# Hybrid mixer and expert layer: the first projections read x before it is normalised, and head 0 gets its decay row from TensorE

### What is the reference?

```python
h = concat(meta_tokens, x)                      # 16 + 256 tokens, D_MODEL = 2048
n = rms(h) * norm_mix_w                         # rms: h * rsqrt(mean(h*h) + eps), one factor for each token
proj = n @ w_in                                 # z, xbc, dt, qkv, gate, a, b, merge gates
dt = softplus(dt_raw + ssd_dt_bias)             # SSD mixer, 32 heads
q, k, v = split(silu(causal_conv4(qkv)))        # gated DeltaNet, 16 heads of 128
g = -exp(gdn_A_log) * softplus(a_raw + gdn_dt_bias); beta = sigmoid(b_raw)
g_cs = cumsum(g) in each chunk                  # decay exponents of each head
lm = strict_lower((k*beta) @ k.T * exp(g_cs_i - g_cs_j)); tinv = inv(lm + I)   # chunked delta rule, state passed on
h += (sig(g_ssd) * (y_ssd @ w_ssd) + sig(g_gdn) * (y_gdn @ w_gdn)) @ w_out
h += peer(rms(h) * norm_ffn_w)                  # product-key routing, 8 heads x 16 experts a token, gathered rows
out = rms(h) * final_norm_w
```

### What was edited?

The units rates, q, k and v of head 0 take `xT`, which is x times the norm's weights but without the token's factor; VectorE applies the factor when it takes their sums out of PSUM. The norm's weights are loaded ahead of x, and the rest of the constants behind the first two weight slots. VectorE and not ScalarE multiplies x by the norm's weights, and normalises x in four pieces between other work, for the units that come later. The matmul that sums the squares now stands between the second and third quarter of rates. Head 0's decay row is spread to all partitions by a matmul with a one-hot stationary operand (`of_head0`), VectorE takes it from PSUM, and the read back from memory is left out for head 0. The turns of `rows` stand between the quarters of k and v, the sums of head 0's norms stand ahead of the rest of v, and the memsets for head 0 move from VectorE to GpSimd. The order of the units is made explicit: q's quarters, then k's and v's, with q turned one quarter into k.

```diff
...
@@ -98,9 +98,9 @@
 S_CONVS_AT = (0, 1, 2, 3, 4)
 G_SILU_AT, G_SUMS_AT, G_ROOTS_AT = 13, 14, 14
 
+FIRST = (("rates", 0), ("q", 0), ("k", 0), ("v", 0))
 weave(("WWWW",), unit("rates", 0), [])
-weave(("N" * KT,), [], unit("q", 0))
-weave(("W" * 8,), unit("k", 0) + unit("v", 0), [])
+weave(("N" * KT + "WWWWWWWW",), unit("k", 0) + unit("v", 0), unit("q", 0))
 G_STARTS, S_STARTS = [], []
 
 
...
@@ -261,9 +261,11 @@
 
         col_gcs, col_ngcs, col_te, col_dt, col_eg = (take(NC, 64) for _ in range(5))
         col_beta, col_nbeta, col_nbeg = (take(NC, 16) for _ in range(3))
-        o_all, o_gate, z_all, y_all, h_own = (take(KT, OWN) for _ in range(5))
+        h_own, s_row = take(KT, OWN), take(SSD_HEADS, OWN)
+        first_at = top[0]
+        o_all, o_gate, z_all, y_all = (take(KT, OWN) for _ in range(4))
         mix = take(2, KT, OWN)
-        s_row, s_start, s_near = (take(SSD_HEADS, OWN) for _ in range(3))
+        s_start, s_near = take(SSD_HEADS, OWN), take(SSD_HEADS, OWN)
 
         raw_at = top[0]
...
@@ -292,10 +294,11 @@
         c_own = take(OWN)
         XC = take(NC, R * SSD_HD)
 
-        x_sq = take(KT, L, at=n_at)
-        xT = take(KT, L, at=head_at)
+        x_sq = take(KT, L, at=head_at)
+        xT = take(KT, L, at=first_at)
         x_rn = take(L)
         rates = take(L)
+        assert top[0] <= raw_at
         rows = take(18, TC, at=group_at - 512)
 
         branch = take(2, KT, OWN, at=head_at)
...
@@ -412,11 +417,15 @@
 
         @block.sync
         def _(sp):
+            w_at, w_n = CONST["w_mix"]
+            sp.dma_start(const[:, w_at:w_at + w_n], const_d[:, w_at:w_at + w_n]).then_inc(X_IN[0], 16)
             for part in range(4):
                 ks = slice(part * QT, (part + 1) * QT)
                 sp.dma_start(xT[:, ks, :], xT_d[:, ks, :]).then_inc(X_IN[part], 16)
-            sp.dma_start(const[:, :], const_d).then_inc(K["const_in"], 16)
             for half in range(N_QUARTERS // 2):
+                if half == 2:
+                    for cols in (slice(0, w_at), slice(w_at + w_n, N_CONST)):
+                        sp.dma_start(const[:, cols], const_d[:, cols]).then_inc(K["const_in"], 16)
                 if half >= RING:
 
                     for q in (2 * (half - RING), 2 * (half - RING) + 1):
...
@@ -462,11 +471,14 @@
 
                         pe.wait_ge(K["wide_in"], COUNT[BEFORE[u]])
                     if kind == "rates":
+                        pe.wait_ge(K["weighed"], part + 1)
+                    elif (kind, n) == ("k", 1):
                         pe.wait_ge(K["normed"], part + 1)
 
                     pe.wait_ge(W_IN[half % RING], 16 * (half // RING + 1))
                 kk, at = part * QT + k, (q % 2) * QW + k * P
-                last = columns(out[:, 0:L], ring[:, half % RING, at:at + P], n_all[:, kk, :], start=(kk == 0),
+                tokens = xT if UNITS[u] in FIRST else n_all
+                last = columns(out[:, 0:L], ring[:, half % RING, at:at + P], tokens[:, kk, :], start=(kk == 0),
                                stop=(kk == KT - 1))
                 if k == QT - 1:
                     last.then_inc(K["quarter_done"], 1)
@@ -490,7 +502,11 @@
                 half = q // 2
                 pe.wait_ge(W_IN[half % RING], 16 * (half // RING + 1))
                 held, out, width = held_of.get(kind, n_own), PA[BANK[u]], WIDTH[kind]
+                if (kind, n) == ("gate", 0) and part == 0:
+                    pe.wait_ge(K["normed"], 4)
                 tokens = held[:, part, :] if held is not n_own else held[:, part, BACK - width:]
+                if UNITS[u] in FIRST:
+                    tokens = xT[:, part, L - BACK:]
                 cols = width * QW // P
                 early = u in EARLY
                 to = EARLY.index(u) * P if early else 0
...
@@ -686,24 +702,37 @@
                 fill(20)
 
 
-            pe.wait_ge(K["const_in"], 16)
+            stream(2)
+            pe.wait_ge(K["const_in"], 32)
             pe.wait_ge(K["sq_added"], 5)
             mm(m[0][:, 0:L], ones, x_sq[:, 0, :], start=True, stop=True).then_inc(K["norm_ss"], 1)
-            stream(G_STARTS[0] - 4)
-
-
-            for n, (src, key, value) in enumerate(((5, "csum", NC), (6, "row_exps", 7), (7, "sp_part", 11),
-                                                   (8, "row_exps", 7), (9, "beta_rows", 1))):
-                pe.wait_ge(K[key], value)
-                if n >= 2:
-                    pe.wait_ge(K["colcp"], n - 1)
+
+            def turn_rows(n, src):
+
                 for c in range(NC):
-                    last = tr(m[1 + n % 2][:, c * 64:(c + 1) * 64],
+                    last = tr(m[COL_BANK[n]][:, c * 64:(c + 1) * 64],
                               rows[0:64, src, c * Q:(c + 1) * Q], ident[0:64, 0:64])
                 last.then_inc(K["colps"], 1)
 
+            stream(ENDS[UNIT_NO["q", 0]] + 1)
+            pe.wait_ge(K["cleared"], 2)
+            pe.wait_ge(K["csum"], NC)
+            columns(m[3][:, 0:TC], of_head0[0:64, :], rows[0:64, 5, :]).then_inc(K["colps"], 1)
+            pe.wait_ge(K["norm_std"], 2)
+            turn_rows(0, 5)
+            pe.wait_ge(K["sp_part"], 11)
+            turn_rows(1, 7)
+            stream(ENDS[UNIT_NO["k", 0]] - 1)
+            pe.wait_ge(K["row_exps"], 7)
+            turn_rows(2, 6)
+            turn_rows(3, 8)
+            items(ITEMS[ENDS[UNIT_NO["k", 0]] + 1] + 2)
+            pe.wait_ge(K["beta_rows"], 1)
+            pe.wait_ge(K["colcp"], 1)
+            turn_rows(4, 9)
+            pe.wait_ge(K["eg_done"], 3)
+            norm_sums(0)
             stream(G_STARTS[0])
-            norm_sums(0)
             for h in range(GDN_HEADS):
                 mixer_g(h)
 
...
@@ -847,9 +876,13 @@
             def take_out(u):
 
                 kind, n = UNITS[u]
+                if IS_WIDE[u] and UNITS[u] in FIRST:
+                    return
                 act.wait_ge(K["quarter_done"], ENDS[u])
                 if IS_WIDE[u]:
-                    out = {"rates": rates, "v": kv_raw[:, 0, TAPS - 1:], "k": kv_raw[:, 1, TAPS - 1:],
+                    if COUNT[u] == 4:
+                        act.wait_ge(K["wide_in"], 3)
+                    out = {"v": kv_raw[:, 0, TAPS - 1:], "k": kv_raw[:, 1, TAPS - 1:],
                            "B": bx_raw[:, 0, TAPS - 1:], "x": bx_raw[:, 1 + n % XB, TAPS - 1:]}[kind]
                     nc.scalar.copy(out, PA[BANK[u]][:, 0:L]).then_inc(K["wide_in"], 1)
                 else:
@@ -870,43 +903,25 @@
                 done[0] = max(done[0], upto)
 
             for part in range(4):
-                act.wait_ge(X_IN[part], 16)
+                act.wait_ge(X_IN[part], 32 if part == 0 else 16)
                 ks = slice(part * QT, (part + 1) * QT)
                 A(x_sq[:, ks, :], xT[:, ks, :], ACT.Square).then_inc(K["norm_sq"], 1)
-            act.wait_ge(K["const_in"], 16)
-
-            def weigh(part):
-
-                for k in range(part * QT, (part + 1) * QT):
-                    last = A(xT[:, k, :], xT[:, k, :], ACT.Copy, scale=C["w_mix"][:, k:k + 1])
-                last.then_inc(K["weighed"], 1)
+            act.wait_ge(K["const_in"], 32)
 
             A(x_rn[:, 0:1], C["eps"], ACT.Sqrt).then_inc(K["norm_std"], 1)
-
-            act.wait_ge(K["norm_sq"], 4)
-            weigh(0)
-            weigh(1)
             act.wait_ge(K["norm_ss"], 1)
             act.wait_ge(K["norm_std"], 1)
             A(x_rn, m[0][:, 0:L], ACT.Sqrt, bias=C["eps"], scale=1.0 / D_MODEL).then_inc(K["norm_std"], 1)
-            weigh(2)
-            weigh(3)
-            stream(4)
-
-
-            act.wait_ge(K["sp_part"], 1)
-            A(rows[0:64, 1, 0:L], rows[0:64, 0, 0:L], ACT.Abs).then_inc(K["sp_act"], 1)
+
+
             act.wait_ge(K["sp_act"], 1)
             A(rows[0:64, 2, 0:L], rows[0:64, 1, 0:L], ACT.Exp, scale=-1.0).then_inc(K["sp_act"], 1)
             A(C["alog"][0:64, :], C["alog"][0:64, :], ACT.Exp).then_inc(K["sp_act"], 1)
-            stream(8)
             act.wait_ge(K["sp_part"], 2)
             A(rows[0:64, 4, 0:L], rows[0:64, 3, 0:L], ACT.Ln).then_inc(K["sp_act"], 1)
-            act.wait_ge(K["zeroed"], 1)
-            act.wait_ge(K["wide_in"], 1)
-            A(rows[0:16, 9, PAD:TC], rates[64:80, :], ACT.Sigmoid).then_inc(K["beta_rows"], 1)
-            stream(16)
-
+            A(EG[:, 0:1], C["eps"], ACT.Exp).then_inc(K["eg_done"], 1)
+
+            stream(ENDS[UNIT_NO["q", 0]])
             act.wait_ge(K["csum"], NC)
             act.wait_ge(K["sp_part"], 12)
             for c in range(NC):
...
@@ -939,33 +952,42 @@
                 act.wait_ge(K["kq_ss"], h + 1)
                 A(kq_rn, m[3][:, 0:L + OWN], ACT.Sqrt, bias=C["eps"]).then_inc(K["kq_root"], 1)
 
-            activate_kq(0)
-            stream(G_STARTS[0])
-            norm_roots(0)
-            act.wait_ge(K["colcp"], 8)
 
             def exponentials_g(h):
 
-                act.wait_ge(K["rows_in"], 16 * (h + 1))
+                gcs = g_row
+                if h:
```

(183 more changed lines are left out.)

### Where does the old version spend its time?

The page is one execution under the profiler, slowest core; times in us unless marked ns, Lnnn a source line. Parts: engine busy times, 40 slices in busy tenths (PEclk is TensorE's granted clock), DMA queues, the critical chain, the costliest instruction groups (busy, mean ns, idle before and its releaser), DMA issues.

```text
span 1077.8 us, 28351 instructions; the slowest of 8 cores (1071.0 to 1077.8 us)
## 1 busy us (share of the span) xinstructions
PE 925.3 (86%) x12365; PEld 617.7 (57%) x12365; DVE 466.5 (43%) x1209; ACT 280.2 (26%) x668; POOL 160.5 (15%) x234
## 2 busy tenths in 40 slices
PE   1889999999999999999999999998677658665665
PEld 0557777777777777777766576768435432222221
DVE  5255554555545545455442343323101455434333
ACT  5333333343333333333310311303101001000001
POOL 0031112222201122222010000000000034332310
PEclk9989999999999999999999999999656665555555
DMA  9977767977799776997776459797999989999997
GB/s 281 343 151 223 233 201 222 308 231 220 223 276 287 217 206 209 323 256 236 252 246 214 123 183 324 242 303 256 340 327 339 325 270 340 343 340 330 342 341 249
DMA packets 69659, 287.55 MB, mean 267 GB/s; under 512 B 7968, under 2 KB 8032, under 8 KB 61216
## 3 DMA queue, kind: packets, MB, share of 16 engines
q1 hardware_dynamic: 58896, 214.46, 61.5%
q0 software_dynamic: 10464, 71.05, 21.6%
q10 hardware_dynamic: 176, 0.23, 0.1%
HBM read 285.34 MB, written 0.36 MB: 265 GB/s over the span
## 4 chain that ended last, share of the span: by engine, by line
PE 65%; DMA 26%; DVE 4%; issue 2%; ACT 2%; SPq 0%; POOL 0%; POOLq 0%; DVEq 0%; ACTq 0%
PE ps_low L445 20%; PE ps_high L445 20%; DMA ring<-up,arena 15%; DMA ring<-w_stream 10%; PE ps_low L499 10%; PE ps_high L452 4%; PE ps_low L452 1%; DMA arena<-const 1%; PE ps_low L827 1%; PE ps_low L527 1%; PE ps_low L601 1%; DVE arena L1369 1%; PE ps_low L608 1%; PE ps_low L639 1%; PE ps_high L820 1%
## 5 line engine op out<-in xcount | busy, mean ns | idle before, releaser
L445 PE MATMUL ps_high<-arena,ring 128*64 128x272 f32 x1728 | 233.1, 398 | 5.3 <-DVE arena L1159 5.3
L499 PE MATMUL ps_low<-ring,arena 128*32 128x128 f32 (+1 forms) x4032 | 189.1, 313 | 34.9 <-DMA ring<-w_stream 30.9
L445 PE MATMUL ps_low<-arena,ring 128*64 128x272 f32 x1664 | 213.0, 400 | 0.0
L499 PEld LDWEIGHTS ps_low<-ring,arena 128*32 128x32 f32 (+1 forms) x4032 | 131.5, 122 | 77.1 <-DMA ring<-w_stream 36.4
L445 PEld LDWEIGHTS ps_high<-arena,ring 128*64 128x64 f32 x1728 | 127.0, 138 | 50.2 <-DVE arena L1159 6.1
L445 PEld LDWEIGHTS ps_low<-arena,ring 128*64 128x64 f32 x1664 | 121.3, 139 | 54.1 <-issue 6.4
L1665 DVE SCALAR_TENSOR_TENSOR arena<-arena,ps_high 128x2048 f32<-128x2048 f32 x32 | 73.2, 2288 | 102.2 <-PE ps_high L820 102.2
L827 PE MATMUL ps_low<-ring,arena 128*32 128x512 f32 x256 | 61.9, 1058 | 55.7 <-DMA ring<-up,arena 45.3
L1207 DVE SCALAR_TENSOR_TENSOR arena<-arena 128x272 f32<-128x272 f32 (+1 forms) x216 | 92.0, 453 | 3.8
L1743 POOL DMA_INDIRECT arena<-down,arena x32 | 30.1, 941 | 403.2 <-DVE arena L1626 317.2
L820 PEld LDWEIGHTS ps_high<-hf_hl,token_of 64*128 64x128 f32 x128 | 37.0, 318 | 64.0 <-issue 38.3
(11 more groups left out here) (271 smaller groups left out, 1049.4 us busy)
## 6 DMA issues: line engine op xcount, KB each, us to landing
ring<-w_stream SPq DMA_DIRECT2D x402, 512.0 KB, 8.6
arena<-gcs_scratch POOLq DMA_DIRECT2D x16, 192.0 KB, 7.3
arena<-xT SPq DMA_DIRECT2D x4, 544.0 KB, 8.7
arena<-const SPq DMA_DIRECT2D x1, 1024.0 KB, 13.9
arena<-gcs_scratch POOLq DMA_DIRECT2D x1, 512.0 KB, 17.3
arena<-down,arena POOLq DMA_INDIRECT x32, 33.0
ring<-up,arena POOLq DMA_INDIRECT x32, 34.2
arena<-xT POOLq DMA_DIRECT2D x1, 256.0 KB, 10.5
```

The costliest lines, as they stand in the source:

```text
L445: last = mm(out[g, :], lhsT[:, g], rhs, start=start, stop=stop)
L499: last = mm(out[j * width:(j + 1) * width, to:to + cols], tokens, ring[:, half % RING, at:at + cols], start=start, stop=(part == KT - 1 or ...
```

### How fast was the old version?

| what | value |
|---|---|
| median of 3 runs | 1080.95 us (1080.19 to 1082.76) |
| profiled execution, its own time | 1079.62 us |
| its span on the slowest core | 1077.8 us (cores: 1071.0 to 1077.8) |
| TensorE matmuls busy | 925.3 us, 86% of the span |
| VectorE busy | 466.5 us, 43% |
| ScalarE busy | 280.2 us, 26% |
| GpSimd busy | 160.5 us, 15% |
| DMA | 287.55 MB, mean 267 GB/s |
| chain of waits by engine | PE 65%, DMA 26%, DVE 4% |

### What was expected?

TensorE was taken to bound the start and the sixteen heads. Rates' 7.5 us plus 8 us of waits less 1.5 us of new waits gave about 14 us, head 0 near 55 us: 1066.5 us, between 1062 and 1072.

### Did it help?

The edit saved 1.2% of the run time.

The changed kernel takes 1067.92 us (1067.57 to 1069.03), against 1081.36 us for the kernel before on the same chip. The ratio is 0.9876, with a 95% interval from 0.986 to 0.9891: 13.4 us less. The profiled execution took 1069.03 us, its span on the slowest core was 1067.0 us (cores: 1057.5 to 1067.0).

The account below looks back on a forecast made before the run.

Parts of the forecast that it names:

- The start of rates: First projection: first weight slots at 15 to 17 us, end near 27 instead of 34.4 us, 7 to 8 us earlier.
- The wait for head 0's normalised k: Ahead of head 0: root, reciprocals and product run under the rest of v, so most of 4.5 us goes.
- The new waits: Behind rates: cumulative sums needed in k's second quarter and VectorE's weighing cost some 1 to 2 us.
- the way to a slower kernel: Stream holds q and k back, head 0 waits on VectorE's longer list, granted clock falls: 1083 us; slower 0.03.
- The wait at q's turn: Between rates and head 0: q's turn waits under k's first quarter, so most of 3.6 us goes.
- The granted clock: Named only for the slower side, where a later granted clock takes the rest; no term in the 14 us.
- The gain should reach the end: Behind head 0's start: heads keep TensorE busy and the last, stream-bound stage begins earlier by as much, about 14 us.

### Why was the forecast right, and where its steps were not?

**The main cause.** The kernel gained 13.4 us because head 0 starts 16.3 us earlier on the mean of the cores (its matrix X is turned at 56.5 us instead of 72.8); of this the sixteen heads give 2.7 us back, and what follows them keeps its length within 0.4 us. The largest single part is that rates, the first projection, starts on x before it is normalised. With the change's parts undone one by one in the changed kernel, head 0's turn came 6.1 us later with the normalisation ahead of rates, 4.4 us later with the norm sums behind v, 0.5 us earlier with the decay row through memory, and 9.9 us later with the three together. With q's turn put back as well it was 0.5 us more, within the scatter of the cores. The last 5.9 us of the 16.3 are in what is left: a shorter chain between rates and head 0. That part was read from the traces and not taken out alone.

**The start of rates: right.** The forecast had the first weights at 15 to 17 us, the constants near 20 and rates ending near 27 us, 7 to 8 us earlier. Rates began at 16.55 us, ScalarE had the constants at 21.2, and rates ended at 27.3, 7.1 us earlier. With the normalisation put back ahead of rates, head 0's turn came 6.1 us later. About 2 us that rates had won were lost again at q, which waits for the weight stream when rates ends that early. And up to 1.2 of the 6.1 us are the weighing by VectorE, which stayed and which ends rates at 35.6 us there, against 34.4 in the kernel before.

**The wait for head 0's normalised k: right.** The forecast let most of this wait of 4.5 us go, since the norm sums now stand ahead of the rest of v. With the sums put back behind v alone, the wait came back with 3.3 us and head 0's turn was 4.4 us later. The other 1.2 us come of ScalarE's shorter list behind v (below).

**The new waits: the right size by the wrong cause.** The forecast took 1 to 2 us off for the cumulative sums, needed in k's second quarter, and for VectorE's weighing. Behind rates TensorE waits 2.0 us in the changed kernel, on its slowest core, and nowhere for either: 1.4 us are the weight stream ahead of q's and k's quarters (0.8 and 0.6), 0.6 us the squares of head 0's k and q by ScalarE, ahead of the norm sums. The stream stood in the forecast only as the way to a slower kernel. That the two amounts agree is luck.

**The wait at q's turn: the right size by the wrong cause.** The forecast let this wait of 3.6 us go because the turn stands under k's first quarter. With the three other parts undone, putting the turn behind two quarters again, and ScalarE's copy of q behind the row exponentials, moved head 0's turn by 0.5 us, and TensorE waited 0.5 us there. The wait had gone chiefly because ScalarE is free earlier: from the end of rates to its copy of q 11.4 us instead of 13.9. VectorE takes rates out of PSUM and makes |x| itself, and ScalarE's table for the exponentials is loaded ahead of the cumulative sums. In the kernel before that load stood between them and the exponentials, 1.28 us. The Trainium skill, "ScalarE: Activation LUTs", section "What ACT_TABLE_LOAD costs", states about 1283 ns for the load and about 1380 ns more for a drain; the trace agrees with the first, and the second does not appear: the exponentials follow 0.02 us behind the load (43.85 + 1.28, then 45.15), and in the changed kernel a load starts 0.02 us behind the activation ahead of it (29.05 + 0.19, then 29.26), with the next activation at 30.55.

**The granted clock: missing from the sum.** In the kernel before TensorE ran slowly behind two of its waits. The windows of the second half of k, behind 3.6 us of idling, and of head 0's first weights, behind 4.5 us (us, TensorE busy and instructions, granted clock, DMA share, GB/s):

```profile
48.97:54.48 5.51, 5.51 (x33) 0.69 1.02 321
69.12:74.18 5.06, 5.05 (x33) 0.52 0.71 215
```

The same stretch of head 0 in the changed kernel:

```profile
54.83:57.50 2.67, 2.67 (x35) 1.00 1.08 156
```

At 0.69 of full speed the half unit took 5.5 us; at 1.00 the same 32 matmuls took 3.8. At 0.52, so almost all at 1.2 GHz, head 0's first stretch took 5.06 us; at 1.00, 2.4 GHz, about 2.7. So the two waits cost about 1.7 and 2.4 us beyond their own length. The 2.4 us are why the turn of head 0's X is 16.3 us earlier, where head 0's first matmul is 69.12 - 54.83 = 14.3 us earlier on the slowest cores, against 14 forecast. The 1.7 us lie within these 14.3. Of them 7.1 are the start of rates, and 7.2 are won between rates and head 0: waits of 3.6, 4.5 and 0.6 us and the 1.7 us, less the new waits of 2.0, 0.8 for the matmuls that spread the decay row and 0.4 by which q's matmuls take longer. The Trainium skill, "TensorE: Matmul & The Clock Gate", section "What's actually happening", states two clock states, 1.2 GHz after idling and 2.4 GHz when busy; by that rule, the trace agrees, with 0.69 and 0.52 behind these waits and 1.00 without them.

**The rest, 5.9 us**, from the traces of one core each (core 4 before, core 6 with all four parts undone): ScalarE free for q's sums 2.5 us sooner after rates, the half of k behind q's turn 1.5 us shorter (3.96 us instead of 5.51, at full clock), the turns of the decay sums behind it 1.3 us shorter, as two of the five stand ahead of q's turn and the others no longer wait for copies between them (0.84 instead of 2.16 us), the wait ahead of head 0's first weights 1.2 us shorter (3.3 us instead of 4.5), as the root's table is loaded beforehand and VectorE takes v out, and these first weights 0.7 us shorter (4.40 us instead of 5.06). That is 7.2 us, where these two cores are 7.4 us apart at the turn; the means of all cores are 5.9 us apart.

**"The gain should reach the end": not quite.** The sixteen heads take 475.9 us instead of 473.2. TensorE stands still in the middle of blocks of matmuls with nothing to wait for: 1.4 us a core in the first 55 us of the heads, none before the change. With head 0 starting earlier, the weight prefetch is not finished, and the DMA engines of one core are 96% to 102% busy from 54 to 94 us (41% in the first 10 us of the heads before). With the prefetch held at 12 slots instead of 16 the stalls were gone on all eight cores, and the heads took 472.6 us. So they come with the deep prefetch. What comes late is, by all that the traces show, TensorE's own instructions: the stall stands at the same instruction on all seven cores, four matmuls later in the kernel that issues four fewer ahead of it, and it comes only where a transfer of an instruction queue appears 1.3 us or less ahead of that block (1.8 us or more on every core without it). Which instructions that transfer carries is not recorded. The stalls over all heads are 3.6 us a core with the change, 2.0 before and 1.6 with less prefetch, so about 1.3 us of the 3.3 between the changed kernel and the one with less prefetch are not accounted for by them. The whole time with less prefetch, 0.9858 of the kernel before, is not clear of the changed kernel's 0.9876.

The two omissions, 2 us more ahead of head 0 and 3 us less behind it, nearly cancelled, and that is part of why 1066.5 us came so near to 1067.9.

### What carries over to other kernels?

A factor for each token commutes with a projection, so the first matmuls can start on raw data and the factor goes into the copy out of PSUM; what is won is the earlier start less what the weight stream then imposes (about 2 of the 8.3 us by which rates ended later with the normalisation put back). A wait ahead of TensorE costs more than its length where the granted clock falls behind it, so count the slow block as well (2.4 us behind a wait of 4.5). When the start of a kernel is shortened, look again at the prefetch: the early lead meets a transfer queue that used to be finished, and TensorE's instructions may then come late behind it (here 1.4 us a core, gone with less prefetch).

### What did the runs show of the hardware?

- The first 32 matmuls of rates took 6.24 us and the next 32 of the same shape 3.89 us, both in stretches for which the record shows a granted clock of 1.00 (16.5 to 22.8 and 23.4 to 27.0 us). The granted clock in the record does not explain this first slowness.
- Stalls of 0.2 to 2.4 us in the middle of a block of matmuls come and go with the depth of a weight prefetch: in the first 55 us of the heads on seven of eight cores with 16 slots ahead, on none with 12. The long one stands at one fixed instruction, and comes only where a packet of the instruction queue appears 1.3 us or less ahead of its block of matmuls.
- Head 0's decay row, written to memory and read back broadcast while the core's DMA engines were busy all the time (share 1.02 and 1.03), took 6.6 us for the 96 KB of the write and 9.8 us for the 192 KB of the read.
